# Query sums inside the attention loop, a per-tile last store and a two-pass index-weight tile

## The diff under test

- In the first chunk the columns of the low part that belong to the 16 index weights are also put into unused columns (32 to 47) of the same tile of `w_hi`; for this tile the third matmul is left out, and its sum is made later by a matmul with two stacked unit matrices (`wi_one`) in place of the transpose.
- The sums of squares of mixer B's queries run in step 1 of the first `attend` loop; VectorE copies them to SBUF there, and ScalarE takes the roots in step 8 of the loop, behind the softplus inputs.
- The last two units of the last chunk are computed tile by tile; each tile is added and stored by itself.

```diff
+            def wi_low(u, js, done):
+                kts = stage[:, u % NR, :].rearrange("p (j c) -> p j c", j=2)
+                hi = w_hi[:, u % NR, :].rearrange("p (j c) -> p j c", j=2)
+                dve.tensor_tensor(hi[:, js, WI0 + 32:WI0 + 48], kts[:, js, WI0:WI0 + 16],
+                                  hi[:, js, WI0:WI0 + 16].bitcast(F32), ALU.subtract).then_inc(done, 1)
...
@@ vector, split
+                if i is None and u < CU:
+                    ch.link(dve.tensor_tensor(w_lo[:, s, :], stage[:, s, :], w_hi[:, s, :].bitcast(F32), ALU.subtract))
+                    wi_low(u, slice(0, 2), lo_ready)
+                    return
...
@@ tensor, product
                     pe.matmul(out, wh, rh, start=first, stop=False)
-                    pe.matmul(out, wh, rl, start=False, stop=False)
-                    mm = pe.matmul(out, wl, rh, start=False, stop=last)
+                    if u < CU and o == WI % 4:
+                        mm = pe.matmul(out, wh, rl, start=False, stop=last)
+                    else:
+                        pe.matmul(out, wh, rl, start=False, stop=False)
+                        mm = pe.matmul(out, wl, rh, start=False, stop=last)
...
@@ tensor, side work of chunk 1
-                            mm = pe.transpose(PS[:, 0, 16 * q:16 * q + 16], zt[0:16, WI, t0:t0 + P],
-                                              ident[0:16, 0:16])
+                            mm = pe.matmul(PS[:, 0, 16 * q:16 * q + 16], zt[0:64, WI, t0:t0 + P], wi_one[0:64],
+                                           start=True, stop=True)
...
@@ tensor, attend
+                    if g0 == 0 and s == 1:
+                        query_sums()
...
                         if g == 0:
-                            pe.wait_ge(qb_sd, 1)
+                            pe.wait_ge(qb_taken, 1)
...
@@ vector, attend
+                    if g0 == 0 and s == 1:
+                        dve.wait_ge(qb_ms, 1)
+                        dve.tensor_copy(sdq[0:16], PS[0:16, 4, 0:T]).then_inc(qb_taken, 1)
...
@@ scalar, attend
+                    if g0 == 0 and s == 8:
+                        softplus_input()
+                        act.wait_ge(qb_taken, 1)
+                        act.activation(sdq[0:16], sdq[0:16], ACT.Sqrt, bias=gcol("eps", rows=slice(0, 16))
+                                       ).then_inc(qb_sd, 1)
...
@@ scalar, before and behind attend
-            act.wait_ge(qb_ms, 1)
-            act.activation(sdq[0:16], PS[0:16, 4, 0:T], ACT.Sqrt, bias=gcol("eps", rows=slice(0, 16))
-                           ).then_inc(qb_sd, 1)
             attend(0, 0, 0)
-            softplus_input()
...
@@ scalar, end
-            act.wait_ge(evac, G_END)
-            act.dma_start(y_out[:, 12:KT], x[:, 12:KT]).then_inc(y_outs, 16)
-            act.wait_ge(y_outs, 64)
+            for o in range(4):
+                act.wait_ge(y_ready, o + 1)
+                act.dma_start(y_out[:, 12 + o], x[:, 12 + o]).then_inc(y_outs, 16)
+            act.wait_ge(y_outs, 112)
...
@@ vector, end
+            for o in range(4):
+                dve.wait_ge(y_done, o + 1)
+                dst = x[:, 12 + o, LIVE]
+                dve.tensor_tensor(dst, PS[:, 4 * ((G_END - 1) % 2) + o, LIVE], dst, ALU.add).then_inc(y_ready, 1)
...
@@ tensor, end
+            chunk(N_UNITS - CU, G_END - 1, hh, hl, cs=LIVE, ks=range(CU - 2))
+            pe.wait_ge(lo_ready, N_UNITS)
+            for o in range(4):
+                for kt in range(KT - 4, KT):
...
+                    pe.matmul(out, wh, hh[:, kt, LIVE], start=False, stop=False)
+                    pe.matmul(out, wh, hl[:, kt, LIVE], start=False, stop=False)
+                    mm = pe.matmul(out, wl, hh[:, kt, LIVE], start=False, stop=kt == KT - 1)
+                mm.then_inc(y_done, 1)
```

More of the change, by code:

```diff
@@ L223, in build @@
         one_row = place("one_row", [P, 16], V + 18432 + KEYS * 4, F32R)
+        wi_one = place("wi_one", [P, 16], V + 18432 + KEYS * 4 + 64)
         hh = place("hh", [P, 16, T], B, F32R)
@@ L276, in build @@
         x_in_s, gains_in_s = [sem(f"x_in_s{i}") for i in range(10)], sem("gains_in_s")
+        y_done, y_ready = sem("y_done"), sem("y_ready")
         x_moved, y_outs = sem("x_moved"), sem("y_outs")
@@ L299, in build @@
             sem("kn_raw"), sem("kn_sq"), sem("kn_ms"), sem("kn_sd"), sem("kn_rinv"), sem("kn_bc"), sem("kn_turned"))
+        qb_taken = sem("qb_taken")
+        wi_one_ready = sem("wi_one_ready")
         kpad_ready, pair_ready = sem("kpad_ready"), sem("pair_ready")
@@ L785, in _ @@
             ch = Chain(dve, dchain)
+            WI0 = P * (WI % 4)
+            def wi_low(u, js, done):
[3 more added lines that the diff above has]
+                                  hi[:, js, WI0:WI0 + 16].bitcast(F32), ALU.subtract).then_inc(done, 1)
             def split(u, i=None, per=0):
@@ L915, in body @@
                         step(u_mlp + 32 + CU * c,
-                             lambda: take_added(u_mlp + 32 + CU * c, g_mlp + c, c, cs, f, 64), f, 64,
+                             (lambda: None) if last and c == 3 else
+                             (lambda: take_added(u_mlp + 32 + CU * c, g_mlp + c, c, cs, f, 64)), f, 64,
                              last=last and c == 3, each=ahead if c == 3 else None)
@@ L923, in _ @@
                 dve.wait_ge(hi_first, u + 1)
-                dve.tensor_tensor(w_lo[:, u, 0:512], stage[:, u, 0:512], w_hi[:, u, 0:512].bitcast(F32),
-                                  ALU.subtract).then_inc(lo_first, 1)
+                ch.link(dve.tensor_tensor(w_lo[:, u, 0:512], stage[:, u, 0:512], w_hi[:, u, 0:512].bitcast(F32),
+                                          ALU.subtract))
+                wi_low(u, slice(0, 1), lo_first)
                 if u == 0:
@@ L929, in _ @@
                 dve.wait_ge(hi_ready, u + 1)
-                dve.tensor_tensor(w_lo[:, u, 512:UNIT], stage[:, u, 512:UNIT], w_hi[:, u, 512:UNIT].bitcast(F32),
-                                  ALU.subtract).then_inc(lo_ready, 1)
+                ch.link(dve.tensor_tensor(w_lo[:, u, 512:UNIT], stage[:, u, 512:UNIT],
+                                          w_hi[:, u, 512:UNIT].bitcast(F32), ALU.subtract))
+                wi_low(u, slice(1, 2), lo_ready)
                 norm_tiles(0, 2 * u + 1, 2 * u + 2)
@@ L1424, in hook @@
                         pe.wait_ge(k_rinv, 1)
+                        pe.wait_ge(wi_one_ready, 1)
                         for j in range(3):
@@ L1531, in _, with query_sums @@
                     ab_side(7)(2 * c + k)
[L1533 to L1541, removed]
+            def query_sums():
+                pe.wait_ge(qkv_evac, 3)
+                pe.wait_ge(qb_sq, 2)
+                for j in range(8):
+                    pe.matmul(PS[0:16, 4, 0:T], sel("sel128", j, 16), sqq[:, j, :], start=j == 0, stop=False)
+                pe.wait_ge(qb_sq, 3)
+                for j in range(4):
+                    c = GAIN["selpair"] + 14 - (8 + 2 * j)
+                    mm = pe.matmul(PS[0:16, 4, 0:T], gains[:, c:c + 16], sqq[:, 8 + j, :], start=False, stop=j == 3)
+                mm.then_inc(qb_ms, 1)
             pe.wait_ge(qa_turned, 2)
@@ L1795, in _ @@
                     chunk(U_CDOUT + CU * c, G_CDOUT + c, moh, mol, i, 2 * CU, 2, cs=LIVE)
-            for f in range(4):
+            for f in range(3):
                 mlp(3, U_MLP1, G_MLP1, 1, f == 0)(f)
+            u0, g0 = U_MLP1 + 3 * 64, G_MLP1 + 3 * 8
+            for c in range(4):
+                chunk(u0 + CU * c, g0 + c, xh, xl, cs=LIVE)
+            for c in range(3):
+                chunk(u0 + 32 + CU * c, g0 + 4 + c, hh, hl, cs=LIVE,
+                      need=(lambda k: pe.wait_ge(hl_ready, 16 + 12 + k // 2 + 1)) if c == 0 else None)
+            chunk(N_UNITS - CU, G_END - 1, hh, hl, cs=LIVE, ks=range(CU - 2))
+            pe.wait_ge(lo_ready, N_UNITS)
+            for o in range(4):
+                for kt in range(KT - 4, KT):
+                    s, c = (N_UNITS - CU + kt // 2) % NR, 512 * (kt % 2) + P * o
+                    wh, wl = w_hi[:, s, c:c + P], w_lo[:, s, c:c + P]
+                    out = PS[:, 4 * ((G_END - 1) % 2) + o, LIVE]
+                    pe.matmul(out, wh, hh[:, kt, LIVE], start=False, stop=False)
+                    pe.matmul(out, wh, hl[:, kt, LIVE], start=False, stop=False)
+                    mm = pe.matmul(out, wl, hh[:, kt, LIVE], start=False, stop=kt == KT - 1)
+                mm.then_inc(y_done, 1)
         @block.gpsimd
@@ L1830, in _ @@
             pool.wait_ge(const_in, 32)
+            pool.wait_ge(pad_zero, 2)
+            for a in (0, 32):
+                e = pool.tensor_copy(wi_one[a:a + 32], ident[a:a + 32, a:a + 16])
+            e.then_inc(wi_one_ready, 1)
             pool.wait_ge(pad_zero, 2)
```

## The program it belongs to

```python
qa, ka, va, qi, ki, wi, cqlat, ckv, kr = split_cols(u @ w_in, AB_SPLITS)   # wi: 16 columns
...
wi = wi * (IDX_HEADS ** -0.5)
qb = (rmsnorm(cqlat, g_qlat) @ w_uq).reshape(nb, t, B_HEADS, B_NOPE + B_ROPE)
qn = rmsnorm(qb[..., :B_NOPE], g_qn)
qr = rope(rmsnorm(qb[..., B_NOPE:], g_qr), pos)
...
oa = attn_a(q, qi, wi, c)          # uses no qb
ob = attn_b(qn, qr, c)
...
hs = hs + sq_relu_mlp(hs, norm_mlp[layer], mlp_w_up[layer], mlp_w_down[layer])   # the last statement, then y
```

## The kernel as it stood

| | before |
|---|---|
| median of 3 runs | 2898.88 us (2898.65 to 2899.49) |
| profiled execution | 2898.78 us, span 2897.0 us |
| mean granted TensorE clock | 0.998 |
| PE / DVE / ACT / POOL busy | 99% / 50% / 37% / 6% of the span |
| chain of waits that ended last | PE 96%, DVE 2%, ACT 1% |
| store of y, 672 KB each, x4 | 3.5 us from issue to landing |
| mean granted clock from 325 to 330 us | 0.67 |

### One profiled run, no edit

How to read it: one execution, slowest core, us unless ns; L and a number is a source line. 1 busy time by engine, 2 the same in 40 slices (tenths; PEclk the granted TensorE clock), 3 DMA queues, 4 the chain that set the end, 5 groups by cost and what they waited for, 6 DMA issues and landing times.

```text
span 2897.0 us, 45125 instructions
## 1 busy us (share of the span) xinstructions
PE 2867.7 (99%) x18725; PEld 2819.2 (97%) x18725; DVE 1436.4 (50%) x1528; ACT 1069.1 (37%) x1231; POOL 185.3 (6%) x110
## 2 busy tenths in 40 slices
PE   9999899999999999999999999999999999999999
PEld 9997689999999999999999999899999999999999
DVE  7677654643443344344466774446443443444443
ACT  5334433432333233233244642434332433433332
POOL 1000002100000000000120341112000000000000
PEclk9999999999999999999999999999999999999999
DMA  6433014444444444444444444344444444444443
GB/s 230 136 107 117 23 52 139 146 139 146 139 146 140 144 142 142 144 141 144 140 150 149 150 156 146 115 146 146 153 149 150 153 146 152 147 152 153 148 151 133
DMA packets 112352, 405.32 MB, mean 140 GB/s; under 512 B 12609, under 2 KB 14193, under 8 KB 112049
## 3 DMA queue, kind: packets, MB, share of 16 engines
q1 hardware_dynamic: 108864, 392.64, 41.3%
q0 software_dynamic: 1616, 6.31, 0.6%
q10 hardware_dynamic: 1696, 3.73, 0.3%
HBM read 396.54 MB, written 6.09 MB: 139 GB/s over the span
## 4 chain that ended last, share of the span: by engine, by line
PE 96%; DVE 2%; ACT 1%; issue 0%; DMA 0%; ACTq 0%; DVEq 0%
PE PS L1318 30%; PE PS L1320 30%; PE PS L1319 30%; PE PS L1445 1%; PE PS L1623 0%; PE PS L1624 0%; PE PS L1394 0%; ACT pr L455 0%; PE PS L1600 0%; DVE pr L860 0%; PE PS L1391 0%; DVE w_lo L790 0%; ACT w_hi L407 0%; PE PS L1752 0%; PE PS L1375 0%
## 5 line engine op out<-in xcount | busy, mean ns | idle before, releaser
L790 DVE TENSOR_TENSOR w_lo<-stage,w_hi 128x1024 fp32r<-128x1024 f32 x740 | 927.2, 1255 | 1199.8 <-ACT w_hi L407 1199.3
L407 ACT ACTIVATE w_hi<-stage 128x1024 fp32r<-128x1024 f32 x740 | 783.5, 1059 | 1640.1 <-PE PS L1320 1634.7
L1318 PE MATMUL PS<-xh,w_hi 128*128 128x336 f32 (+1 forms) x3264 | 1027.1, 315 | 1.0 <-DVE kk L1019 0.6
L1320 PE MATMUL PS<-xh,w_lo 128*128 128x336 f32 (+1 forms) x3264 | 1021.9, 313 | 0.0
L1319 PE MATMUL PS<-xl,w_hi 128*128 128x336 f32 (+1 forms) x3264 | 1020.3, 313 | 0.0
L1318 PE MATMUL PS<-hh,w_hi 128*128 128x336 f32 (+1 forms) x2048 | 640.6, 313 | 0.0
L1320 PE MATMUL PS<-hh,w_lo 128*128 128x336 f32 (+1 forms) x2048 | 640.0, 312 | 0.0
L1319 PE MATMUL PS<-hl,w_hi 128*128 128x336 f32 (+1 forms) x2048 | 639.1, 312 | 0.0
L1318 PEld LDWEIGHTS PS<-xh,w_hi 128*128 128x128 f32 x3264 | 612.8, 188 | 4.6 <-issue 1.1
L1319 PEld LDWEIGHTS PS<-xl,w_hi 128*128 128x128 f32 x3264 | 615.3, 189 | 1.1
L1320 PEld LDWEIGHTS PS<-xh,w_lo 128*128 128x128 f32 x3264 | 612.7, 188 | 0.0
(11 more groups left out here) (313 smaller groups left out, 1500.7 us busy)
## 6 DMA issues: line engine op xcount, KB each, us to landing
stage<-in_wstream SPq DMA_DIRECT2D x740, 512.0 KB, 3.3
out_y<-x ACTq DMA_DIRECT2D x4, 672.0 KB, 3.5
out_s<-so POOLq DMA_DIRECT2D x8, 256.0 KB, 2.7
x<-in_x_in SPq DMA_DIRECT2D x6, 336.0 KB, 7.7
dmask<-in_ret POOLq DMA_DIRECT2D x4, 352.0 KB, 4.8
stage<-in_wstream SPq DMA_DIRECT2D x4, 256.0 KB, 3.7
s<-in_s_in POOLq DMA_DIRECT2D x1, 1024.0 KB, 5.1
x<-in_x_in SPq DMA_DIRECT2D x4, 168.0 KB, 3.7
```

Source lines behind the costliest of these rows:

```text
L407: act.activation(w_hi[:, s, :], stage[:, s, :], ACT.Copy).then_inc(hi_ready, 1)
L790: dve.tensor_tensor(w_lo[:, s, :], stage[:, s, :], w_hi[:, s, :].bitcast(F32), ALU.subtract).then_inc(lo_ready, 1)
L1318: pe.matmul(out, wh, rh, start=first, stop=False)
L1320: mm = pe.matmul(out, wl, rh, start=False, stop=last)
```

## Timing with the edit

Change in run time: -0.23%.

| | before | after |
|---|---|---|
| median, 9 runs each | 2898.88 us (2897.32 to 2900.45) | 2891.97 us (2890.13 to 2894.38) |
| ratio | | 0.9977, 95% interval 0.9968 to 0.9985 |
| profiled execution, its span | 2898.78 us, 2897.0 us | 2892.86 us, 2890.7 us |
| mean granted clock | 0.998 | 0.997 |

The account below looks back on a forecast made before the run. TensorE, busy for 99% of the span, was taken to bound the kernel. First chunk 1.8, sums and softplus steps 3.3 and end 1.9 summed to 7.0 us less: 2891.9 us, range 2889.2 to 2894.6.

Parts of the forecast that it names:

- The sums fill waits but are longer than them: Mixer B's query sums, moved behind the second scores: the wait and idle time are saved, not the sums' 6.9 us: 3.0 us.
- The softplus steps off the key copy: Start of the attention loop: two small softplus steps no longer stand before ScalarE's key copy, saving 0.3 us.
- Sixteen matmuls fewer in the first chunk, of which twelve count: First chunk: two of 24 matmuls go in each of eight units; six units' worth counts, 1.8 us.
- the first two units' gain is waited away: First chunk: the third unit is already held by its split, so the first two units' saving is lost waiting.
- slack for its small copy: First chunk: VectorE gets a small copy per unit and was said to have slack enough for it.
- Index weights, three matmuls for three transposes: Index-weight tile: three transposes become three matmuls of like size, changing nothing.
- The end: Behind the last matmul: addition from 1.49 to 0.45 us, store from 3.5 to 2.6 us, 1.9 us less.
- The expected way to a slower kernel: Moved sums and nearby scores: clock at half returns about 10 us, giving 2902 us; chance of slower 0.03.

## Afterwards

### Why the prediction was right, and where its terms were off

The prediction was 2891.9 us, 7.0 us less than before; the kernel took 2891.97 us, and 2891.70 when timed again. The main cause is the order of work on TensorE at the start of mixer A's attention loop. The twelve matmuls that sum the squares of mixer B's queries no longer stand ahead of the first scores, where they waited 1.65 us for VectorE's copy of the queries, but behind the second scores, where TensorE would else have stood idle. With all else changed and only the sums put back ahead of the scores, the kernel took 2895.35 us, 3.4 us more (0.4 us of it is VectorE's new copy of the sums, which then stands in the way of the transposes); with only the sums, their copy and the root moved, it took 2895.62 us against 2899.07 before. In the traces the stretch from VectorE's last copy of mixer B's queries to the first value matmul of mixer B is 3.57 us shorter, both with one fall of the granted clock in it (60.22 to 56.65 us) and with none (58.68 to 55.11).

Term by term:

- **The sums fill waits but are longer than them (3.0 us forecast).** Right in mechanism, slightly undersized. Measured from VectorE's copy of the queries, the first transposes came 3.60 us earlier, where the sum of the visible idle times, 1.65 + 0.25 + 1.19, is 3.09. The rest is the restart behind each wait: before, the last projection matmul started at 274.73 us and would have been followed at its pace at 274.88, but the next one started at 276.69, which is 1.81 us and not 1.65; the other two waits cost 0.42 us where 0.25 was idle and 1.36 where 1.19 was. The Trainium skill, TensorE: Matmul & The Clock Gate, "Step-by-step: what each phase is for", says that the drain of a matmul is hidden only while another follows it; the trace agrees, with 0.16 to 0.17 us at each wait beyond the idle time that it reports. VectorE took a part of it back, since the row maxima of the third scores came only 3.26 us earlier (before, they had not waited for TensorE at all), and 3.24 us was kept by the next transposes. With eleven of the twelve sums left out these maxima came another 3.63 us earlier and the time fell by 4.1 us, so about half of the sums' 6.9 us is still on the path, as was forecast.
- **The softplus steps off the key copy (0.3 us).** Right: TensorE's wait for ScalarE's copy of the keys, ahead of the second key unit of mixer B, fell from 0.62 to 0.28 us. The root with its table load, 1.28 + 0.57 us on ScalarE, delayed nothing on TensorE: the next two waits are 1.08 and 1.00 us before and after. The wait after the change:

```profile
322.14 0.45 PE L1348 MATMUL PS<-lath,w_hi 128*128 128x464 f32 x1 [0.28 <-ACT kn L642]
```

- **Sixteen matmuls fewer in the first chunk, of which twelve count (1.8 us).** Right in size: from the third unit on, the chunk took 20.44 us in place of 22.34. That the first two units' gain is waited away is seen too: with the last chunk put back and all else changed, TensorE waited for the third unit and began it at 13.65 us, before at 13.66. But VectorE did not have slack for its small copy there. From ScalarE's start on the third unit to TensorE's first matmul of it, it is 3.55 to 3.56 us in all five profiles with the copy and 3.33 before, 0.23 us more. Over all profiles the start up to the end of this chunk was 33.84 to 34.80 us with two matmuls and 35.71 to 36.00 with three, 1.6 us between the means. The 34.80 is the profiled run of the changed kernel, where two transfers landed late and the third unit began at 14.36 us; without it the means differ by 1.8 us. The wait ahead of the third unit, with the last chunk put back:

```profile
13.65 0.42 PE L1342 MATMUL PS<-xh,w_hi 128*128 128x336 f32 x1 [0.30 <-DVE xl L828]
```

- **Index weights, three matmuls for three transposes (nothing forecast).** This step failed. Between the end of the first chunk and VectorE's last copy of mixer B's queries each kernel with the new tile took 239.31 to 239.36 us, each with the old one 239.04 to 239.08, 0.3 us more. The two views of the same place, before and after:

```profile
61.55 0.35 PE L1429 MATMUL PS<-cst,zt 16*128 16x16 f32 x3
61.83 0.42 PE L1318 MATMUL PS<-xh,w_hi 128*128 128x336 f32 x1
```

```profile
60.26 0.73 PE L1465 MATMUL PS<-wi_one,zt 64*128 64x16 f32 x6
60.92 0.42 PE L1348 MATMUL PS<-xh,w_hi 128*128 128x336 f32 x1
```

  Three transposes are three records, three plain matmuls of the same type are six. "Of like size" was said of the shapes, and it was overlooked that each such matmul is two records and costs 0.22 us where a transpose costs 0.09.
- **The end (1.9 us).** Right in time, by two misses that cancel. In the span the tail fell from 5.0 to 2.8 us, 2.2 us: the addition from 1.49 to 0.49 us, and the store, from its issue to the end of the span, from 3.5 to 2.3, where 2.6 was estimated. The regrouped matmuls cost nothing: from the addition before the last chunk to the last addition it is 28.10 us with either form. But the time of every run of a kernel with the four small stores is about 2.13 us longer than its span, with the one large store 1.81 us; 0.32 us of the gain comes back outside the span. That three stores more have to be closed there is only a guess. The Trainium skill, DMA: Bandwidth & Descriptors, "Anatomy of one DMA — SWDGE (gpsimd) path", splits a transfer on that path into a fixed part of about 2.0 us and its bytes at 436 GB/s; an estimate by it is 2.4 us for 168 KB and 3.6 us for 672 KB. The stores here were issued by ScalarE, and the traces have 1.9 and 3.0 us from issue to landing, so the difference agrees roughly and the fixed part is smaller here.

The sum of what was measured is 1.6 - 0.3 + 3.6 + 2.2 - 0.3 = 6.8 us, against 7.0 forecast and 6.9 measured. The exact hit is partly luck: the clock and the first loads move single runs by more than the terms were off. The expected way to a slower kernel, a clock fall on the moved sums priced at 10 us, did not come about in the changed kernel: its granted clock is 1.00 from 276 to 296 us. With eleven of the twelve sums left out it did fall right behind them (0.66 from 280 to 285 us), and that cost about 0.8 us. From the first value matmul of mixer B to the last addition it is 0.4 us longer in both profiles of the changed kernel than in the one before. All of it arises in the first 102 us of that stretch, where the clock falls lie; behind them all eight profiles agree to 0.06 us. Its cause was not looked for further.

### What to carry to other kernels

Where TensorE bounds a kernel, look for its waits in a pipelined loop's first steps, and put independent matmuls there from just ahead of the loop: the gain is the wait plus the idle time, not the length of what is moved, and another engine's own chain caps it. When one part of a change is put back and the median doesn't move as it should, cut the profiles at the same instructions and compare stretch by stretch before any theory is changed: the new end seemed worth 0.2 us in one median here and 3.4 in another, while its stretch was 2.2 us shorter every time.

### What was not expected of the hardware

- The granted clock falls to half after short waits of TensorE in the attention part, and not in the same places from run to run of nearly the same code; a fall over the second key unit costs 1.57 us, and the times of the kernel before lie in two groups about 2.0 us apart (medians 2897.39 and 2899.40 us). In these 18 runs 8 lie in the lower group, in the 35 others between 2896 and 2901 us only 6, so a median depends on how many runs fall into each. The Trainium skill, TensorE: Matmul & The Clock Gate, "A second HAM failure mode: psum-queue depth-cycling", has frequent short idle times between groups of matmuls make the clock go back and forth; the traces agree, since the falls lie in the stretch from 280 to 380 us, where such waits are (in the kernel before 1.08, 0.62, 1.80 and 3.25 us among them), and the windows from 380 to 440 us have the full clock.
- Three 16 x 128 transposes of fp32 cost 0.28 us to the next matmul's start, three plain fp32 matmuls onto the same 16 columns (64 rows in place of 16) 0.66 us.
- Splitting a last store into four made the time beyond the span 0.32 us longer (2.13 against 1.81 us); the two ranges, 2.07 to 2.19 and 1.75 to 1.88 us, do not meet.
